# One projection unit fewer ahead of the attention steps: the gates unit moves behind v1 in a fused transformer kernel

**Profiler page.** How to read it: one execution, slowest core, us unless ns; L and a number is a source line. 1 busy time by engine, 2 the same in 40 slices (tenths; PEclk the granted TensorE clock), 3 DMA queues, 4 the chain that set the end, 5 groups by cost and what they waited for, 6 DMA issues and landing times.

```text
span 2839.4 us, 33536 instructions
## 1 busy us (share of the span) xinstructions
PE 2729.9 (96%) x12326; PEld 2183.1 (77%) x12326; DVE 1507.9 (53%) x2008; ACT 998.0 (35%) x1581; POOL 192.6 (7%) x148
## 2 busy tenths in 40 slices
PE   8999999999999999999999999999988998899998
PEld 6888877778888888888877778888765777778646
DVE  5444256665444254442477654442375677536763
ACT  4322134444322142322344442222343333324542
POOL 1000032101000010000221010000101000000000
PEclk9999999999999999999999999999998999999989
DMA  3222232112222222222221122222221122222101
GB/s 139 99 97 98 97 104 67 53 38 101 97 98 96 96 90 98 97 97 98 99 82 59 45 82 96 96 96 96 89 82 38 63 75 97 87 84 97 67 1 60
DMA packets 72435, 237.81 MB, mean 84 GB/s; under 512 B 8208, under 2 KB 14608, under 8 KB 72336
## 3 DMA queue, kind: packets, MB, share of 16 engines
q1 hardware_dynamic: 72048, 235.68, 24.6%
q10 hardware_dynamic: 288, 0.79, 0.1%
HBM read 230.15 MB, written 2.10 MB: 82 GB/s over the span
## 4 chain that ended last, share of the span: by engine, by line
PE 77%; DVE 10%; ACT 4%; DVEq 3%; issue 2%; DMA 2%; POOL 1%; SPq 1%; ACTq 0%; POOLq 0%
PE bank L374 16%; PE bank L375 16%; PE bank L376 16%; PE score L374 5%; PE score L375 5%; PE score L376 5%; DVE w_lo L357 2%; PE flip_bank L374 2%; PE flip_bank L375 2%; PE flip_bank L376 2%; ACT w_hi L317 1%; PE score L1047 1%; DMA tmp<-tmp 1%; SPq L436 1%; PE flip_bank L1069 1%
## 5 line engine op out<-in xcount | busy, mean ns | idle before, releaser
L357 DVE TENSOR_TENSOR w_lo<-w_raw,w_hi 128x1024 fp32r<-128x1024 f32 x431 | 529.8, 1230 | 596.7 <-ACT w_hi L317 584.8
L374 PE MATMUL bank<-h_hi,w_hi 128*128 128x512 f32 x1736 | 694.3, 400 | 31.2 <-DVE w_lo L357 25.5
L375 PE MATMUL bank<-h_lo,w_hi 128*128 128x512 f32 x1736 | 682.9, 393 | 0.0
L376 PE MATMUL bank<-h_hi,w_lo 128*128 128x512 f32 x1736 | 682.7, 393 | 0.0
L317 ACT ACTIVATE w_hi<-w_raw 128x1024 fp32r<-128x1024 f32 x431 | 450.8, 1050 | 373.9 <-DMA w_raw<-stream 373.4
L374 PEld LDWEIGHTS bank<-h_hi,w_hi 128*128 128x128 f32 x1736 | 330.8, 191 | 106.2 <-issue 26.6
L376 PEld LDWEIGHTS bank<-h_hi,w_lo 128*128 128x128 f32 x1736 | 330.1, 190 | 70.1
L375 PEld LDWEIGHTS bank<-h_lo,w_hi 128*128 128x128 f32 x1736 | 330.9, 191 | 69.1 <-issue 2.1
L513 ACT ACTIVATE hid_hi<-tmp 128x512 f32 (+1 forms) x88 | 55.7, 632 | 408.8 <-DVE tmp L691 408.8
L374 PE MATMUL score<-h_hi,w_hi 128*128 128x512 f32 x448 | 175.9, 393 | 7.2 <-DVE w_lo L357 7.2
L375 PE MATMUL score<-h_lo,w_hi 128*128 128x512 f32 x448 | 175.5, 392 | 0.0
(11 more groups left out here) (523 smaller groups left out, 4104.1 us busy)
## 6 DMA issues: line engine op xcount, KB each, us to landing
w_raw<-stream SPq DMA_DIRECT2D x431, 512.0 KB, 3.2
tmp<-tmp SPq DMA_DIRECT2D x64, 64.0 KB, 2.0
x_tok<-x SPq DMA_DIRECT2D x4, 512.0 KB, 6.8
out<-out_tok SPq DMA_DIRECT2D x8, 256.0 KB, 2.4
tab_in_f<-tables SPq DMA_DIRECT2D x1, 704.0 KB, 9.4
cos_sin<-rope ACTq DMA_DIRECT2D x1, 512.0 KB, 4.3
tab<-tables SPq DMA_DIRECT2D x1, 417.0 KB, 8.2
pos_i<-positions ACTq DMA_DIRECT2D x1, 256.0 KB, 3.3
```

Source lines behind the costliest of these rows:

```text
L357: nc.vector.tensor_tensor(w_lo[:, s, :], w_raw[:, s, :], w_hi[:, s, :].bitcast(F32), ALU.subtract).then_inc(lo_ready, 1)
L374: nc.tensor.matmul(dst, whi, xhi, start=start, stop=False)
L375: nc.tensor.matmul(dst, whi, xlo, start=False, stop=False)
L376: return nc.tensor.matmul(dst, wlo, xhi, start=False, stop=stop)
```

**Old kernel.**

- median of 3 runs: 2836.7 us (2836.07 to 2841.2)
- the profiled execution: 2841.2 us, span 2839.4 us
- mean granted TensorE clock: 0.977
- TensorE matmul (PE) busy: 2729.9 us, 96%
- VectorE (DVE) busy: 1507.9 us, 53%
- ScalarE (ACT) busy: 998.0 us, 35%
- GpSimd (POOL) busy: 192.6 us, 7%
- chain that ended last: PE 77%, DVE 10%, ACT 4%, DVE's queue 3%

**Task.**

```python
def _hybrid_mixer(h, w_in, forget_bias, lq1, lk1, lq2, lk2, subln, w_out, lambda_init):
    proj = h @ w_in
    fq, fk, fv, ff, dq, dk, dv = jnp.split(proj, IN_OFFSETS, axis=-1)
    ...
    log_f = jax.nn.log_sigmoid((ff + forget_bias).astype(jnp.float32))
    cum_f = jnp.cumsum(log_f.transpose(0, 2, 1), axis=-1)
    ...
    q_d = _apply_rope(to_heads_d(dq), cos, sin)
    k_d = _apply_rope(to_heads_d(dk), cos, sin)
    ...
    o_f, o_d = _causal_block_attention(q_f, k_f, v_f, cum_f, q_d, k_d, v_d, lam)
    o_d = _rmsnorm(o_d, subln) * (1.0 - lambda_init)
    ...
    return jnp.concatenate([o_f, o_d], axis=-1) @ w_out
```

**Modification.**

`AHEAD` goes from 6 to 5, and the gates unit goes from place 5 of the order to place 6, behind v1. The units ahead of step 0 are then q0, k0, v0, q1, k1. What was done in the sixth round ahead (the high and low part of v0, the high parts of q1 and k1, the rotary add of k1) is put into step 0 of the queues of ScalarE and VectorE, and `turn_v(0)` goes directly ahead of step 0 on TensorE. `DENSE`, which says how many slices are done by the start of a step, is worked out anew from `AHEAD`. `GATES_AT` is now computed, and its value stays 3.

```diff
-        MIX_ORDER.insert(5, ("gates", 0))
+        MIX_ORDER.insert(6, ("gates", 0))
...
-        AHEAD = 6
+        AHEAD = 5
...
-        GATES_AT = 3
+        GATES_AT = next(k for k in range(PACED + 1) if MIX_ORDER.index(("gates", 0)) in EVACS_AT[k])
...
                 for i in range(AHEAD):
                     act_cut(n0 + i + 2)
-                    if i == 5:
-                        v_high(0)
                     kind, g = MIX_ORDER[i - 2] if i >= 2 else ("", 0)
                     if kind in ("q", "k"):
                         high_half(kind, g)
-                high_half("k", 1)
                 for k in range(NSTEP + 1):
                     g, b = k // TB, k % TB
                     for i in CUTS_AT[k]:
                         act_cut(n0 + i)
+                    if k == 0:
+                        high_half("q", 1)
                     if k >= 2:
                         flip_high(k - 2)
                     if k < NSTEP:
                         exps(k)
+                    if k == 0:
+                        high_half("k", 1)
+                        v_high(0)
...
                 for i in range(AHEAD):
                     dve_cut(n0 + i + 2)
-                    if i == 5:
-                        v_low(0)
                     evacuate(i)
                     kind, g = MIX_ORDER[i - 1] if i else ("", 0)
                     if kind in ("q", "k"):
...
                     if k >= 2:
                         flip_low(k - 2)
+                    if k == 0:
+                        rope_add("k", 1)
...
                         gates_part(k - GATES_AT - 3)
+                    if k == 0:
+                        v_low(0)
...
                     if i == 0:
                         pe_sum_squares(r - 1)
-                    if i == 4:
-                        turn_v(0)
+                turn_v(0)
                 for k in range(NSTEP):
```

**Forecast.** Where the change acts, everything was taken to wait for TensorE, except at attention step 0, where it waits for VectorE. The sum 2 x (6 - 3.5 + 1), about 7 us slower, gave 2844 us, range 2836 to 2853.

**After the run.** Slower: a run takes 0.59% more time than it did.

The changed kernel takes 2854.7 us (median of 4 runs, 2850.5 to 2858.0) where the kernel before takes 2836.7 us (median of 4 runs, 2836.1 to 2841.2): 18.0 us slower, a ratio of 1.0059 with a 95% interval of 1.0042 to 1.0077. The profiled executions lie closer together (2850.9 and 2841.2 us, spans 2849.1 and 2839.4 us, mean clock 0.977 in both), 9.7 us instead of 18.0: that of the kernel before lies 4.5 us over its median, and that of the changed kernel 3.8 us under its own.

A forecast was written before the change was run, and what follows sets the result against it.

The forecast's parts named there:

- v1 would stand on v0's split: Attention step 0: v0's split ends at about 426.2 us, 1.3 us after v1's present start; TensorE stands about 11 us, not 4.8.
- the rotary chains would not move: Ahead of step 0, first mixer: the rotary chains of q1 and k1 keep their times.
- the loss of 6 us per mixer: At the scores of step 1, each mixer is estimated to lose 6 us.
- The gain given back later: Later steps, with 5.7 instead of 5.4 slices, fill 3 to 4 us of waits of 7.4 and 2.7 us per mixer.
- a later k2: Later steps: k2 is finished a step later relative to its use, which may add 1 us.
- the way to a faster kernel: Later steps: denser steps remove nearly all waits and slow-clock stretches, over 6 us per mixer; 2830 us; chance of faster 0.1.

**Why the prediction was right in direction and too small in size.**

The main cause of the 18.0 us is the place of v0's split in the queues. Unit v1 writes the bank in which v0 is split, and it is the first projection work of step 0, so TensorE stands until that split is done. The change put the split behind k1's rotary addition and the weighing of step 0 on VectorE, and behind the exponentials and k1's high part on ScalarE. TensorE then waited 12.3 us in each mixer, where it had waited 4.8 and 0.8 us. With nothing moved but that split, which then stood ahead of both rotary additions and of the exponentials, the changed kernel took 2839.5 us instead of 2854.7, and the wait was 0.8 us.

The forecast was 2844 us with a range of 2836 to 2853; 2854.7 us was measured. Point by point:

- That v1 would stand on v0's split, behind both rotary additions, the exponentials with their table load and the weighing, was right. The split's end was put at 426.2 us and came at 426.8; the wait was put at 11 us and was 12.3. The prediction's own rows give 11.6: 4.8 us of wait, 1.3 us later, and 5.5 us of work gone ahead of it.
- That the rotary chains would not move was off: k1's product left GpSimd at 423.1 us before and at 421.6 us after, and its addition ended at 427.1 us before and at 423.4 us after. It did not help, since the split only began 2.7 us behind the addition, after a weight cut (1.14 us in VectorE's queue) and the weighing (1.06 and 0.35 us).
- The step that failed is the loss of 6 us per mixer by the scores of step 1. One unit less had been done by then, which is 5.5 us of work. In the first mixer those scores came 2.2 us later than before, so 7.7 us were lost. In the second they came 10.5 us later, of which 5.9 were brought along from the first: 4.6 and 5.5 make 10.1 us. The one figure taken from the first mixer was used for both, although the second one waited only 0.8 us there (and 2.6 us at the scores of step 1), and so had less idle time to trade for the new one.
- The clock behind the wait was left out of the sum. In the first mixer, after the 12.3 us without a matmul, the granted clock was 0.50, the 1.2 GHz level, from 426.9 to 432.2 us, and the five slices of step 0 took 6.1 us instead of 3.5. In the second mixer they took 5.0 us. Behind the shorter waits of the kernel before they took 5.6 us in the first mixer, with 4.7 us at 0.57 of the clock, and 3.5 us in the second, at 1.00; so the slow slices were a new cost of 0.5 and 1.5 us. The Trainium skill, "TensorE: Matmul & The Clock Gate", section "What's actually happening", says that the gate has these two levels and that activity releases it; this trace agrees, with 0.50 behind the wait and 0.99 in the next stretch.
- The gain given back later was overrated. It was put at 3.5 us per mixer, less 1 us for a later k2. The waits of the transposes did fall, from 7.4 to 3.5 us and from 8.1 to 3.5. But waits for the low part of k, which the kernel before has nowhere, came to 5.9 and 5.7 us, at the scores of steps 8 and 12 in the first mixer. By the plan of slices the units k2 and k3 now finish in steps 5 and 9 instead of 4 and 8, one step closer to their use. From the scores of step 1 to those of step 31 the two mixers won back 1.8 and 0.5 us. With v0's split early in both, the kernel with five units ahead has this exchange of waits against the one with six, and the two took the same time (2839.5 and 2839.7 us): the exchange and the missing unit together cost nothing clear of noise there. What the exchange alone is worth, no run shows.
- The sum by the traces is then 5.9 us in the first mixer and 9.6 in the second, 15.5 us against the 7 forecast; the medians say 18.0. The profiled pair of runs shows only 9.7, as the profiled execution of the kernel before was 4.5 us over its median and that of the changed kernel 3.8 us under its own.

How the parts of the change share the loss: the late place of v0's split alone, with six units still ahead and v1 still behind the gates unit, cost 9.7 us (2846.4 us). Taking the gates unit out of the time ahead and putting it behind v1 costs nothing when v0's split stands first (2839.5 us with five units, 2839.7 with six), but 8.3 us when it stands late (2854.7 against 2846.4), since the unit was what covered part of the wait. It covers it from within step 0 as well: with five units ahead, the late split, and the gates unit back ahead of v1 as the first work of step 0, the kernel took 2847.8 us. So 6.9 of the 8.3 us are the price of v1 standing first, and the 1.4 us left for the smaller number of units ahead are not clear of noise. What the prediction gave as the way to a faster kernel, that denser steps would remove nearly all later waits, did not come: the waits were replaced.

The profiled runs fall in the same three groups by when the scores of the last step of the second mixer start, against the kernel before: 15.5 us later in the changed kernel, 8.7 with the late split and six units ahead, 6.4 with the gates unit ahead of v1, and 0.8 and -0.1 with the early split and five or six units. The middle two stand in the other order than their medians, which again shows no price of the smaller number of units ahead. From there to the end of the span, where nothing was changed, the six runs took 1201.7 to 1207.4 us, so single executions differ by several us for reasons behind the steps. Open is whether the 3 us between the two kernels with the early split and the kernel before are real: at 1.0008 (0.9999 to 1.0018 and 0.9998 to 1.0017) both intervals hold 1.

**What to carry to other kernels.**

When an operation is moved in the queue of an in-order engine, list what it now stands behind, ask which other engine's next work needs it, and add up the longest of those chains, with the slow-clock stretch that a long TensorE wait brings behind it. A unit of work ahead of a stage is worth its length only while a wait stands behind it: the same 5.5 us unit was worth nothing with the split first and 8.3 us over two mixers with the split late, and 6.9 of these came back when it merely stood ahead of the waiting unit again. Where a stage occurs twice, work out each occurrence from its own rows, since one may have idle time to trade and the other none.

**What the runs showed of the hardware.**

- VectorE's addition of k1, the same instruction on the same shapes, took 1.74 us while GpSimd was subtracting q_lo (from 421.59 us on), and 0.69 us for q1 when GpSimd was idle at 418.31 us. In the kernel before it was the other way round: 1.73 us for q1 beside a GpSimd multiplication, 0.67 us for k1 while GpSimd was idle. The first weighing beside GpSimd's k_lo took 1.06 us, and 0.35 us in the kernel before, with GpSimd idle. The Trainium skill, "GPSIMD Engine Reference", section "Specifications", says that GpSimd shares its SBUF interfaces with VectorE, with contention for instructions that have two SBUF inputs; the addition agrees. In the changed kernel both instructions lie in the very chain that TensorE waited for, and lengthen it by 1.05 and 0.71 us.
- Equal issues landed at different times. The four transfers of q1's rotation were issued from 411.93 us in the kernel before and from 411.84 us in the changed one, with the same 2.41 us of issuing, but GpSimd started on them at 417.69 us in the one and 415.80 us in the other. Over the six profiled runs it took 3.95 to 5.76 us from the first issue to that start. The later landing lies in the chain behind the 4.8 us wait of the first mixer before, so this pair of traces probably understates the loss there.
